# Squares of two chunks added on GpSimd ahead of the sum over the partitions, in four norms of a decoder trunk

**Trace summary.** The page is one execution under the profiler, slowest core; times in us unless marked ns, Lnnn a source line. Parts: engine busy times, 40 slices in busy tenths (PEclk is TensorE's granted clock), DMA queues, the critical chain, the costliest instruction groups (busy, mean ns, idle before and its releaser), DMA issues. The chain is left out here.

```text
span 1951.3 us, 36450 instructions
## 1 busy us (share of the span) xinstructions
PE 1826.1 (94%) x13517; PEld 1686.8 (86%) x13517; DVE 1007.4 (52%) x1750; ACT 724.1 (37%) x1224; POOL 327.1 (17%) x442
## 2 busy tenths in 40 slices
PE   8999889999899999999999999798989999999996
PEld 7999678888588999999999998454579999999996
DVE  4663444442435766667224434464635666768223
ACT  4343333322245333335224312444444433336221
POOL 1454233442100222222000000000000222221000
PEclk8999899997799999999999999899999999999998
DMA  4222111000521222223221226768811222222322
GB/s 165 65 85 88 55 33 34 12 22 20 173 65 43 89 83 86 75 86 102 86 87 64 76 76 224 234 220 289 272 55 54 78 84 86 75 86 74 97 90 76
DMA packets 89568, 188.63 MB, mean 97 GB/s; under 512 B 9378, under 2 KB 39458, under 8 KB 89106
## 3 DMA queue, kind: packets, MB, share of 16 engines
q1 hardware_dynamic: 88962, 185.26, 29.7%
q0 software_dynamic: 528, 2.32, 0.3%
HBM read 176.00 MB, written 11.55 MB: 96 GB/s over the span
## 5 line engine op out<-in xcount | busy, mean ns | idle before, releaser
L589 PE MATMUL PB<-parts,wparts 128*128 128x288 f32 x9312 | 1261.0, 297 | 22.8 <-DVE wparts L558 11.7
L589 PEld LDWEIGHTS PB<-parts,wparts 128*128 128x128 f32 x9312 | 1251.2, 190 | 28.3 <-DVE wparts L558 22.0
L548 ACT ACTIVATE wparts<-ring 128x1024 fp32r<-128x1024 f32 x198 | 209.9, 1060 | 700.9 <-PE PB L589 700.6
L558 DVE TENSOR_TENSOR wparts<-ring,wparts 128x1024 fp32r<-128x1024 f32 x174 | 213.0, 1225 | 294.7 <-ACT wparts L548 285.3
L876 POOL COPY cnew<-arena 128x2 f32 (+1 forms) x106 | 116.0, 1095 | 346.4 <-DVE arena L801 343.6
L813 DVE SCALAR_TENSOR_TENSOR arena<-arena,ffw 128x512 f32<-128x512 f32 x176 | 132.9, 755 | 21.6 <-DVE arena L814 12.8
L798 DVE TENSOR_TENSOR arena<-PB,rstd_in 128x288 f32<-128x288 f32 x88 | 40.3, 458 | 131.6 <-PE PB L589 131.6
L852 DVE SCALAR_TENSOR_TENSOR arena<-arena,dnw 128x512 f32<-128x512 f32 x54 | 58.1, 1076 | 32.8 <-ACT arena L751 27.6
L775 ACT ACTIVATE arena<-arena,ffw 128x512 f32<-128x512 f32 x88 | 63.8, 725 | 29.9 <-issue 17.4
L1339 POOL TENSOR_TENSOR arena<-arena,pconst 128x768 f32<-128x768 f32 (+1 forms) x31 | 53.7, 1731 | 121.4 <-DVE arena L1245 60.8
L553 POOL TENSOR_TENSOR wparts<-ring,wparts 128x1024 fp32r<-128x1024 f32 x24 | 57.5, 2394 | 75.5 <-ACT wparts L548 75.5
(11 more groups left out here) (300 smaller groups left out, 2014.3 us busy)
## 6 DMA issues: line engine op xcount, KB each, us to landing
ring<-in_w SPq DMA_DIRECT2D x198, 512.0 KB, 3.5
arena<-in_kpages SPq DMA_DIRECT2D x64, 256.0 KB, 5.3
arena<-in_vpages SPq DMA_DIRECT2D x64, 256.0 KB, 4.6
arena<-in_kpages SPq DMA_DIRECT2D x64, 128.0 KB, 2.3
arena<-in_vpages SPq DMA_DIRECT2D x64, 128.0 KB, 2.4
membuf<-in_w SPq DMA_DIRECT2D x8, 512.0 KB, 6.3
arena<-in_state_dn SPq DMA_DIRECT2D x6, 512.0 KB, 6.0
o_dns_s<-arena SPq DMA_DIRECT2D x6, 512.0 KB, 3.9
```

What stands on the lines that cost most here:

```text
L548: nc.scalar.activation(wparts[:, 0, k, :], ring[:, k, :], ACT.Copy).then_inc(hi_ready, 1)
L558: nc.vector.tensor_tensor(wparts[:, 1, k, :], ring[:, k, :], wparts[:, 0, k, :].bitcast(F32), ALU.subtract).then_inc(lo_ready, 1)
L589: last = nc.tensor.matmul(dst(b), wparts[:, part, k, block * P:(block + 1) * P], x[:, row_, b * HALF:(b + 1) * HALF], start=start and part ...
```

**Old kernel.**

| what | value |
|---|---|
| median of 3 runs | 1954.3 us (1948.78 to 1955.04) |
| profiled execution | 1953.15 us |
| its span | 1951.3 us |
| granted TensorE clock, mean | 0.962 |
| PE busy | 1826.1 us (94%) |
| DVE busy | 1007.4 us (52%) |
| ACT busy | 724.1 us (37%) |
| POOL busy | 327.1 us (17%) |

**Task.**

```python
def rms_norm(x, gain):
    xf = x.astype(jnp.float32)
    y = xf * lax.rsqrt(jnp.mean(xf * xf, axis=-1, keepdims=True) + EPS)
    return (y * gain.astype(jnp.float32)).astype(x.dtype)

proj = rms_norm(h, norm_mix_pre[0]) @ w_in_a[0]                 # norm mix_pre0
f = conv_ffn(rms_norm(h, norm_ffn_pre[l]), ..., ffn_w_up[l], ...)  # ffn_pre0, ffn_pre1
kv = rms_norm(h, kv_norm) @ w_kv                                # norm kv
```

**Patch.** GpSimd adds the squares of two neighbouring chunks (`pool_pairs`), and TensorE sums the four results over the partitions instead of eight. There are four buffers of squares, so ScalarE squares chunks 0 to 3 without a wait, and from chunk 4 on waits for the sum of the pair that held the buffer. The sums of pairs 0 and 1 stand ahead of the products of chunks 3 and 5, those of pairs 2 and 3 ahead of chunk 6. The norm of the memory tokens keeps its own sums.

```diff
-        sq = allv[:, BIG - 2:BIG, :]
+        sq = allv[:, BIG - 4:BIG, :]
...
-        def stats_of(pe, name, k):
-
-            pe.wait_ge(sq_ready, squares[name] + k + 1)
+        def stats_of(pe, name, p):
+
+            pe.wait_ge(sq_paired, paired[name] + p + 1)
             for b in range(2):
-                last = nc.tensor.matmul(PB[:, 4 + b, 0:HALF], ones, sq[:, k % 2, b * HALF:(b + 1) * HALF],
-                                        start=k == 0, stop=k == KD - 1)
+                last = nc.tensor.matmul(PB[:, 4 + b, 0:HALF], ones, sq[:, p % 2 * 2, b * HALF:(b + 1) * HALF],
+                                        start=p == 0, stop=p == KD // 2 - 1)
             last.then_inc(sq_summed, 1)
+
+        def pool_pairs(pool, name):
+
+            for p in range(KD // 2):
+                a, b = sq[:, p % 2 * 2, :], sq[:, p % 2 * 2 + 1, :]
+                pool.wait_ge(sq_ready, squares[name] + 2 * p + 2)
+                nc.gpsimd.tensor_tensor(a, a, b, ALU.add).then_inc(sq_paired, 1)
...
-                if c >= 2:
-                    act.wait_ge(sq_summed, squares[norm] + c - 1)
-                nc.scalar.activation(sq[:, c % 2, :], hT[:, c, :], ACT.Square).then_inc(sq_ready, 1)
+                if c >= 4:
+                    act.wait_ge(sq_summed, summed[norm] + c // 2 - 1)
+                nc.scalar.activation(sq[:, c % 4, :], hT[:, c, :], ACT.Square).then_inc(sq_ready, 1)
...
-            act.wait_ge(sq_summed, squares[norm] + KD)
+            act.wait_ge(sq_summed, summed[norm] + KD // 2)
...
-            for c in range(KD - 3):
-                stats_of(pe, norm, c)
+            for c in range(KD - 1):
+                if c in (3, 5):
+                    stats_of(pe, norm, c // 2 - 1)
+                if c == KD - 2:
+                    stats_of(pe, norm, 2)
+                    stats_of(pe, norm, 3)
                 chunk(c)
-            for c in range(KD - 3, KD):
-                stats_of(pe, norm, c)
-            for c in range(KD - 3, KD):
-                chunk(c)
+            chunk(KD - 1)
...
+            pool_pairs(pool, "mix_pre0")
             pool.wait_ge(loaded, LOADS)
...
                 if layer:
-
+                    pool_pairs(pool, "kv")
...
+                pool_pairs(pool, f"ffn_pre{layer}")
                 pool.wait_ge(hid, HID[f"mix_post{layer}"])
```

More of the change, by code:

```diff
@@ L241, in build @@
         mem_done, mem_out, z_gated = sem("mem_done"), sem("mem_out"), sem("z_gated")
+        sq_paired = sem("sq_paired")
         sq_ready, sq_summed, rstd_ready, normed = sem("sq_ready"), sem("sq_summed"), sem("rstd_ready"), sem("normed")
@@ L280, in build @@
         squares = {n: sum(SQUARES[:i]) for i, n in enumerate(NORMS)}
+        PAIRED = [KD // 2 if "pre" in n or n == "kv" else 0 for n in NORMS]
+        paired = {n: sum(PAIRED[:i]) for i, n in enumerate(NORMS)}
+        SUMMED = [KD if n == "mem" else p for n, p in zip(NORMS, PAIRED)]
+        summed = {n: sum(SUMMED[:i]) for i, n in enumerate(NORMS)}
         xflat = xnT[:, :, :].rearrange("p c n -> p (c n)")
@@ L404, in act_mem_stats @@
                 if k >= 2:
-                    act.wait_ge(sq_summed, squares["mem"] + k - 1)
+                    act.wait_ge(sq_summed, summed["mem"] + k - 1)
                 nc.scalar.activation(acc[:, k % 2, 0:N_MEM], mem_x(k), ACT.Square).then_inc(sq_ready, 1)
-            act.wait_ge(sq_summed, squares["mem"] + KD)
+            act.wait_ge(sq_summed, summed["mem"] + KD)
             act_exp(act, rstd, N_MEM, act_rstd(act, rstd, 0, 0, N_MEM))
```

**Forecast.** TensorE set the norms' pace; once relieved, VectorE's chain of residuals and low parts sets the end. About +5.9 us in three norms and 1.5 won in the first give +4.4; partly hidden, 1958 us, range 1946 to 1965.

**Outcome.** Change in run time: +0.52%.

The changed kernel takes 1962.51 us (median of 6 runs, 1959.72 to 1966.23) against 1953.84 us before in the same comparison (6 runs): a ratio of 1.0052, with a 95% interval of 1.0034 to 1.007. The medians differ by 8.7 us (0.44%) and the means by 10.2 us (0.52%, as the ratio has it). It is slower by half a per cent. The profiled execution took 1959.89 us, with a span of 1958.1 us.

What follows compares the result with a forecast made beforehand.

Steps and rivals of the forecast that it cites:

- The hold of VectorE by GpSimd: VectorE operations on two SBUF operands stand still until GpSimd's addition ends; three additions of about 1.32 us in a norm.
- The three norms: Norms after a residual: +1.7 us, near +2.1 in the two up-projections, about +5.9 us in all three.
- last addition: Fourth GpSimd addition, in a residual norm's chain after ScalarE's copy and square (1.45 us): 1.35 us, followed by a sum (0.9).
- two chunks: End of a residual norm: two chunks of products follow the last sum, where three followed before; first unit ends near 1517.8.
- table load: In the two up-projections it comes after the later root, making their norms near +2.1 us instead of +1.7.
- the last residual: In a residual norm, three GpSimd additions ahead of it push it back by about 4 us, to some 1511.4.
- What would happen without the hold: If GpSimd does not hold up VectorE's additions, three norms win about 2.4 us each, the first 2; time about 1945 us.
- The first norm: VectorE idles 1.75 us ahead of each low part there, so the additions cost nothing and about 1.5 us are won.

**Why the prediction was right about the direction and the norms, and short on the sum.**

The forecast was 1958 us with a range of 1946 to 1965, built as +5.9 us in three norms, -1.5 us in the first norm and nothing elsewhere. The measured time was 1962.51 us, +8.7 us against 1953.84 (ratio 1.0052, 1.0034 to 1.007). It lies in the range, but the largest chance (0.48) had been given to a change within 0.3%; slower by over 0.3%, as it came out, had 0.33. Its sum of +4.4 us fell 4.3 us short: some 1.6 us of that lie in the first norm and 2.5 us in a half clock of TensorE (a granted clock of 0.50, 1.2 instead of 2.4 GHz) that the sum did not have.

**Main cause.** In each of the three norms that follow a residual, four sums fewer save less than the new order and GpSimd's additions cost. By the means of the three norms: 26.08 us before; 27.93 with the new order alone (eight sums, no additions on GpSimd), +1.85; 24.11 when half the sums are left out as well (GpSimd's additions cut to 16 of 576 columns), -3.82; 25.47 when GpSimd is busy for as long but only writes, +1.36; 28.03 when it really adds, +2.56. The net is +1.95 us a norm, 5.85 us in three; the shares are those of this sequence of kernels. Behind two of the norms the half clock adds 1.5 and 1.0 us in the changed kernel's profile. Together that is 8.3 us, where the medians differ by 8.7. No single part may be called the culprit: without GpSimd's additions but in the new order, the kernel was as slow (1.0063, 1.0037 to 1.009), and with writes in place of the additions, order and half the sums kept, it was level with before (1.0021, 0.9993 to 1.0049).

**The hold of VectorE by GpSimd: right.** The forecast took from one row of a convolution that a VectorE operation on two SBUF operands stands still until GpSimd's addition ends, and counted three such stops of about 1.3 us in a norm. They came at 1.16 us each (1.97 us instead of 0.81), and with writes of the same length on GpSimd the longest of 40 low parts took 0.82 us. So it is GpSimd's reading, not its being busy, that stops VectorE. Of the 3.5 us of stops in a norm, 2.56 reached its end. The Trainium skill (SBUF — State Buffer, section Who interferes with whom) says that a VectorE instruction with two SBUF inputs contends with a GpSimd instruction that reads SBUF, and not with one that only writes it; both runs agree.

**The three norms: right in size.** +1.7 us for the norm ahead of the keys and +2.1 for each up-projection were forecast; +1.6 and +2.1 came. The sum reached them by adding up the chain (hold, last addition, two chunks, table load), and two misses in it offset each other: in the second up-projection's norm the last residual came 3.5 us later (4 forecast), and from there to the end of the last sum it took 4.2 us (3.7 forecast). To that extent the match is luck. The sum did not show that the new order is dear by itself; that came out only when the eight sums were run in it. There TensorE starts with products at VectorE's pace and waits between them, and the sums it could have done meanwhile stand in one block of sixteen matmuls ahead of the root.

**What would happen without the hold: too hopeful.** 1945 us were given for that case, 2.4 us won in each of the three norms and 2 in the first. With writes of the same length, which hold up nothing, the three norms won 0.5, 0.9 and 0.5 us, a quarter of that, the first norm 1.8 to 2.5, and the time was level with before (1.0021). What the forecast left out is the new order's own price, 1.85 us a norm. Even with additions of 16 columns, which are short as well, the three norms won 1.8, 2.3 and 1.8 us and the first norm about 3, and the time was level with before (0.9993, 0.9966 to 1.0021), as 3 us went back at half clock; the rest of that gain lies inside the interval or was lost in other stages, which was not tried.

**The first norm: the step that failed.** The forecast was that the additions cost nothing there, since VectorE idles 1.75 us ahead of each low part of a chunk, and that 1.5 us are won. The first norm took 25.2 to 25.8 us in the three kernels with full additions, against 25.27 and 26.00 in two profiles of the kernel before: nothing was won. It took 23.51 us in the profile in which GpSimd wrote for as long instead of adding, so the gain was there and the reading took it. In the kernel before, that idle time stands ahead of the last four chunks only (1.74 to 2.00 us); ahead of the second chunk it is 0.60 us, and 0.70 ahead of the low part of the second weight unit (a unit is one 128x1024 block of weights). Early in the norm an addition held up the low part of the second weight unit (2.03 us instead of 1.23), and TensorE waited 1.29 us for it, against 0.38 beside the writes. The products behind it then ran longer at a step of 0.24 us instead of 0.13, the step that products also have where the granted clock is 0.50: to between 17.2 and 18.7 us from the start of the kernel, against 14.4 to 14.9 in the three kernels of the same order without full additions. That the hold lengthens this stretch fits these six profiles and is not shown apart: matmuls put ahead of the first chunk did not shorten it to that (17.2 us), and one of two profiles of the kernel before has it to 16.4 us. The last addition stood in the chain as in the other norms (TensorE waited 0.98 us for it).

**Half clock behind the up-projections' norms: missing from the sum.** TensorE's wait for the second pair of weight units grew from 1.62 to 2.15 us there, after a stretch in which it was busy for 14.26 of 19 us instead of 15.58 of 15.6. It went on at a granted clock of 0.50, and the next 192 products took 27.2 and 26.6 us instead of 25.7. Behind the norm for the keys, with a wait of 1.66 us, the clock stayed full. In the five kernels with the new order and nothing in the wait, nine of ten such places had the longer time; the tenth, with the same wait, had not. With four idle matmuls in the wait the clock stayed full behind all three norms, and the ratio was 1.0034 (0.0018 less, but the intervals overlap). The Trainium skill (TensorE: Matmul & The Clock Gate, section What's actually happening) says that a throttled clock is the default state and that activity releases it; the run with the idle matmuls fits this, as the clock did not fall when TensorE had work in the wait.

**What stays open.** Adding up norms, first norm and half clock, against the mean of the two profiles of the kernel before, gives +0.43% for the changed kernel (0.52 measured), +0.45 for eight sums in the new order (0.63), +0.30 with the idle matmuls (0.34) and -0.31 for additions of 16 columns (-0.07), all within the intervals; for the writes it gives -0.13%, below an interval that begins at -0.07. The stages between the norms differ by up to 9 us among profiles (1823.2 to 1832.4 us), and what part of that a kernel causes was not tried. The longest of them, from the first norm to the next, took 581.3 to 582.1 us in the three kernels with full additions, 577.3 to 578.4 in the three of the same order without, and 576.3 and 579.5 in the two profiles of the kernel before; over all stages the changed kernel and the first profile of the kernel before came out level (1827.6 us each).

**What to carry to other kernels.**

Moving small elementwise work to an idle GpSimd is not free when VectorE works on two SBUF operands at that time: here an addition that takes GpSimd 1.46 us at the end of a norm, where it stops nothing, stopped VectorE for 1.16 us further ahead. Count each such addition as a stop of VectorE for most of its length, also where VectorE has idle time on average, and look in the trace for a place where both already work at once to price it. When sums or other fillers are moved behind the work that waits for them, ask what the engine will do in the waits that they filled, and how much later the result that they feed will come; try the new order with the old work to see its own price. When an engine is relieved in a stretch, look at its clock just behind it.

**What the runs showed of the hardware that was not expected.**

GpSimd waits for VectorE too. All sixteen additions of 16 columns ended 0.07 to 0.09 us after the VectorE operation that ran when they began: they took 0.61 to 0.69 us where that operation had just begun, and 0.28 us where it was nearly through. In the kernel with additions of 16 columns, norm ffn_pre1 (the VectorE operations end at 1493.17 and 1505.23):

```profile
1492.42 0.75 DVE L549 TENSOR_TENSOR hT<-hT,arena 128x576 f32<-128x576 f32 x1
1492.58 0.67 POOL L394 TENSOR_TENSOR arena<-arena 128x16 f32<-128x16 f32 x1 [286.47 <-ACT arena L529]
...
1504.41 0.82 DVE L507 SCALAR_TENSOR_TENSOR parts<-hT,gains,parts 128x576 fp32r<-128x576 f32 x1 [0.84 <-ACT parts L515]
...
1505.03 0.28 POOL L394 TENSOR_TENSOR arena<-arena 128x16 f32<-128x16 f32 x1 [3.50 <-ACT arena L529]
```

The products of one up-projection ran at two paces in different executions, both at a granted clock of 1.00: 40 us held 303 of them in the kernel before and 310 in the changed one. Windows of the products (stretch, length, PE and PEld busy us and counts, granted clock, DMA share, GB/s), before and then changed:

```profile
1560.00:1600.00 40.00, 40.00 (x303) 40.00 (x302) 1.00 0.28 85
```

```profile
1572.00:1612.00 40.00, 40.00 (x310) 40.00 (x309) 1.00 0.29 89
```

Over the second up- and down-projection the profiled execution of the changed kernel was about 5 us shorter than that of the kernel before (413.67 us against 418.75). This is no gain of the change: the kernel with eight sums in the same order took 420.3 us there.
